# Broadcasting normalisation rows by DMA instead of by products, in a two-layer decoder trunk

## The diff under test

The 14 products on TensorE and the 14 copies on ScalarE go, with the waits around them. GpSimd issues one transfer for each row instead, which reads the row of 2 KB from DRAM once for each of the 128 partitions (256 KB written). Panels take turns in three slots, the third of which is the silu buffer, which phase "m" does not use. Rows 0 and 1 are loaded in "f0", row 2 at the start of "m", rows 3 to 5 when the normalisation of panel i - 3 is done, and the last norm's rows at the start of "f1". The bias rows still come by products.

```diff
--- before.py
+++ after.py
@@ -96,19 +96,6 @@
 
 ROW_AT = {"bias": 0, "ln_g": 2 * EJ, "ln_b": 3 * EJ, "final": 4 * EJ}
 ROWS = 32
-SPREAD = [("ln_g", 0, ("f0", "u", 2, "after")), ("ln_b", 0, ("f0", "u", 3, "after")),
-          ("ln_g", 1, ("f0", "u", 4, "after")), ("ln_b", 1, ("f0", "u", 5, "after"))]
-SPREAD += [("ln_g", 2, ("m", "u", 1, "in")), ("ln_b", 2, ("m", "u", 1, "after")),
-           ("ln_g", 3, ("m", "u", 2, "after")), ("ln_b", 3, ("m", "u", 3, "in")),
-           ("ln_g", 4, ("m", "u", 3, "after")), ("ln_b", 4, ("m", "u", 4, "in")),
-           ("ln_g", 5, ("m", "u", 4, "after")), ("ln_b", 5, ("m", "u", 5, "in")),
-           ("final", 0, ("f1", "d", 0, "after")), ("final", 1, ("f1", "d", 1, "after"))]
-SPREAD_OF = {(kind, i): n for n, (kind, i, _) in enumerate(SPREAD)}
-SPREAD_AT = {step: n for n, (_, _, step) in enumerate(SPREAD)}
-SPREAD_BEFORE = {phase: sum(step[0] in earlier for _, _, step in SPREAD)
-                 for phase, earlier in (("f0", ()), ("m", ("f0",)), ("f1", ("f0", "m")))}
-
-
 def pieces(j):
 
     found, at = [], 0
@@ -285,7 +272,6 @@
         row_stage = place("row_stage", PHASE_AT + 56 * KB, [3 * ROWS, BANK])
         row_parts = place("row_parts", PHASE_AT + 68 * KB, [P, BANK], FR)
         pick = place("pick", PHASE_AT + 70 * KB, [P, 2, ROWS])
-        row_pick = place("row_pick", PHASE_AT + 70 * KB + 256, [P, ROWS], FR)
         junk = place("junk", PHASE_AT + 48 * KB, [P, D])
 
         w_ld = [sem(f"w_ld_{s}") for s in range(RAW_SLOTS)]
@@ -326,9 +312,9 @@
                              "n_half", "n_ms", "n_rstd"))
         silu_done, hid_done, ht_turned, ht_hi_done, ht_lo_done = (
             sem(n) for n in ("silu_done", "hid_done", "ht_turned", "ht_hi_done", "ht_lo_done"))
-        rows_ld, row_hi_done, row_lo_done, rows_padded, row_picked, row_spread, row_kept = (
-            sem(n) for n in ("rows_ld", "row_hi_done", "row_lo_done", "rows_padded", "row_picked", "row_spread",
-                             "row_kept"))
+        rows_ld, row_hi_done, row_lo_done, rows_padded = (
+            sem(n) for n in ("rows_ld", "row_hi_done", "row_lo_done", "rows_padded"))
+        row_ld = [sem(f"row_ld_{slot}") for slot in range(3)]
         root_zero, root_made, root_turned, root_kept, bias_picked, biased = (
             sem(n) for n in ("root_zero", "root_made", "root_turned", "root_kept", "bias_picked", "biased"))
         gelu_done, v_stat, mv_done, v_ms, v_rstd = (
@@ -389,14 +375,13 @@
 
             if kind == "final":
                 return final_gain[:, half(i)]
-            return (ln_g if kind == "ln_g" else ln_b)[:, i % 2, :]
+            if i % 3 == 2:
+                return silu[:, 0 if kind == "ln_g" else 1, :]
+            return (ln_g if kind == "ln_g" else ln_b)[:, i % 3, :]
 
         def gated_bank(k):
 
             return 2 + (k % 4 if k < EJ else k % 2)
-
-        def wait_row(eng, kind, i):
-            eng.wait_ge(row_kept, SPREAD_OF[kind, i] + 1)
 
         def key_bank(i):
 
@@ -818,7 +803,8 @@
                     rows_half(u, parts, 1, False, at == len(rows) - 1)
                     if at == 0 and n < 4:
                         pe.wait_ge(h_added, 2 * n - 1)
-                        wait(pe, row_kept, SPREAD_BEFORE[MAIN[n - 1][0]])
+                        if n == 3:
+                            pe.wait_ge(root_kept, 1)
                         turn(n, 0, h)
 
             def mixed(u):
@@ -914,25 +900,8 @@
                                  vn_hi[:, j % 2, at:at + size], vn_lo[:, j % 2, at:at + size], True, True)
                 mm.then_inc(sp_ready, 1)
 
-            def spread(*step):
-
-                if step in SPREAD_AT:
-                    n = SPREAD_AT[step]
-                    if n == 0:
-                        pe.wait_ge(row_lo_done, 1)
-                        pe.wait_ge(rows_padded, 1)
-                        pe.wait_ge(row_picked, 1)
-                    kind, i, _ = SPREAD[n]
-                    row = ROW_AT[kind] + i
-                    wait(pe, row_kept, n)
-                    if n == SPREAD_BEFORE["m"]:
-                        pe.wait_ge(root_kept, 1)
-                    pe.matmul(ps[:, 7, :], row_pick[:, row:row + 1].to_broadcast([P, P]), row_parts[:, :], start=True,
-                              stop=True).then_inc(row_spread, 1)
-
             for phase, order in MAIN:
                 first_panels(phase, order)
-                spread(phase, *order[1], "after")
                 late = []
                 for item, j in order[2:]:
                     if item == "g":
@@ -946,7 +915,6 @@
                         if k >= 4:
                             pe.wait_ge(gelu_done, k - 3 if k < EJ else k - 1)
                         features_product(phase, st.units[phase, item, j], BANK, gated_bank(k), range(KT // 2))
-                        spread(phase, item, j, "in")
                         if k == 2:
                             bias_product(0, True)
                             bias_product(1, True)
@@ -971,7 +939,6 @@
                                 rows_half(u, parts, 0, False, u == st.ends[phase] - 1)
                             if item == "d2":
                                 rows_half(*late.pop(0), 1, False, False)
-                    spread(phase, item, j, "after")
                 second_halves(late, TURN[phase] + 1)
 
         @block.scalar
@@ -1220,18 +1187,6 @@
                 nc.scalar.activation(ht_hi[:, n % 2, 0:tiles, :], ps[:, 6, 0:tiles * P].rearrange(
                     "p (k t) -> p k t", t=P), ACT.Copy).then_inc(ht_hi_done, 1)
 
-            def keep_row(*step):
-
-                if step in SPREAD_AT:
-                    n = SPREAD_AT[step]
-                    kind, i, _ = SPREAD[n]
-                    if kind == "ln_g":
-                        wait(act, vn_scaled, i - 1)
-                    elif kind == "ln_b":
-                        wait(act, vn_shifted, i - 1)
-                    act.wait_ge(row_spread, n + 1)
-                    nc.scalar.activation(row_at(kind, i), ps[:, 7, :], ACT.Copy).then_inc(row_kept, 1)
-
             def pick_bias(k):
 
                 wait(act, biased, k - 3)
@@ -1259,12 +1214,8 @@
                 turn_hi(n, 1)
                 norm_square(n)
                 for item, j in order:
-                    if (phase, item, j, "in") in SPREAD_AT and (item, j) != ("u", 1):
-                        cuts(min(st.end(phase, item, j) + AHEAD - 1, st.ends[phase] + 2))
-                        keep_row(phase, item, j, "in")
                     if st.count(phase, item, j):
                         cuts(min(st.end(phase, item, j) + AHEAD, st.ends[phase] + 2))
-                    keep_row(phase, item, j, "after")
                     if item == "g":
                         act.wait_ge(unit_used, st.end(phase, item, j))
                         act.wait_ge(n_rstd, n)
@@ -1298,8 +1249,6 @@
                             act.wait_ge(vn_shifted, i + 1)
                             wait(act, sp_ready, i - 1)
                             nc.scalar.activation(vn_hi[:, i % 2, :], vt[:, i % 2, :], ACT.Copy).then_inc(vn_hi_done, 1)
-                            if i == 0:
-                                keep_row("m", "u", 1, "in")
             norm_square(4)
             act.wait_ge(n_rstd, 4)
             act.wait_ge(final_gained, 2)
@@ -1559,8 +1508,7 @@
                 nc.vector.bn_stats(vstat[:, j, :], v[:, half(j)]).then_inc(v_stat, 1)
 
             def normalise(i):
-                wait_row(dve, "ln_g", i)
-                wait_row(dve, "ln_b", i)
+                dve.wait_ge(row_ld[i % 3], 32 * (i // 3 + 1))
                 dve.wait_ge(v_rstd, 1)
                 wait(dve, vn_lo_done, i - 1)
                 nc.vector.scalar_tensor_tensor(out=vt[:, i % 2, :], in0=v[:, half(i)], scalar=mv[:, 0:1],
@@ -1664,7 +1612,7 @@
             for i in range(2):
                 if i:
                     add_residual(4, 1, st.total)
-                wait_row(dve, "final", i)
+                dve.wait_ge(row_ld[i], 64 + 16)
                 dve.wait_ge(h_added, 7 + i)
                 nc.vector.tensor_tensor(final_gain[:, half(i)], final_gain[:, half(i)], h[:, half(i)], ALU.mult
                                         ).then_inc(final_gained, 1)
@@ -1735,16 +1683,30 @@
                 pool.dma_start(row_stage[i * ROWS:(i + 1) * ROWS, :], dram["rows"]).then_inc(rows_ld, 16)
             pool.dma_start(pick[:, :, :], dram["pick"]).then_inc(rows_ld, 16)
             pool.dma_start(ws_raw[:, :, :], dram["ws"]).then_inc(ws_ld, 16)
+            def load_ln(i):
+                for kind in ("ln_g", "ln_b"):
+                    pool.dma_start(row_at(kind, i), dram["rows"][ROW_AT[kind] + i].partition_broadcast(P)
+                                   ).then_inc(row_ld[i % 3], 16)
+
             for phase, order in MAIN:
                 n = TURN[phase]
                 norm_root(n)
+                if phase == "m":
+                    pool.wait_ge(hid_done, FJ)
+                    load_ln(2)
```

(8 more changed lines are left out.)

## The computation

```python
def swiglu(h, w_gate, w_up, w_down):
    return (jax.nn.silu(h @ w_gate) * (h @ w_up)) @ w_down

def gmlp_mixer(h, w_in, b_in, ln_g, ln_b, w_s, b_s, w_out):
    z = jax.nn.gelu(h @ w_in + b_in)            # 1024 -> 6144
    u, v = z[..., :E], z[..., E:]               # E = 3072
    v = layer_norm(v, ln_g, ln_b)
    vc = v.reshape(B, S // C, C, G, E // G)     # C = 128, G = 8
    ws = w_s * jnp.tril(jnp.ones((C, C), dtype=w_s.dtype))
    sv = jnp.einsum('gts,bnsgc->bntgc', ws, vc) + b_s.T[None, None, :, :, None]
    return (u * sv.reshape(B, S, E)) @ w_out

def reference(x, ...):
    h = x
    for i in range(2):
        h = h + mixer_i(rms_norm(h, norm_mix[i]))        # gla, then gmlp
        h = h + swiglu(rms_norm(h, norm_ffn[i]), w_ffn_gate[i], w_ffn_up[i], w_ffn_down[i])
    return rms_norm(h, norm_final)
```

## Where the time went without the edit

| what | before |
|---|---|
| device time, two runs | 495.44 and 510.33 us (median 502.88) |
| profiled execution | 497.46 us |
| its span on the slowest core | 495.6 us (cores 488.2 to 495.6) |
| TensorE matmul busy | 478.6 us (97%) |
| VectorE busy | 400.5 us (81%) |
| ScalarE busy | 352.3 us (71%) |
| GpSimd busy | 58.3 us (12%) |
| moved by DMA | 136.92 MB |

### Its profile

One profiled execution on the slowest core, in us unless ns is written; L12 is line 12 of the kernel. 1 busy time (PEld: TensorE's weight loads), 2 busy tenths in 40 slices (PEclk: granted clock), 3 DMA queues, 4 the chain that ended last, 5 costly groups with the idle time before them and its releaser, 6 DMA issues.

```text
span 495.6 us, 6167 instructions; the slowest of 8 cores (488.2 to 495.6 us)
## 1 busy us (share of the span) xinstructions
PE 478.6 (97%) x2335; PEld 393.5 (79%) x2335; DVE 400.5 (81%) x384; ACT 352.3 (71%) x393; POOL 58.3 (12%) x60
## 2 busy tenths in 40 slices
PE   8895999999999999999999999999999999999995
PEld 3684888887889977888889888887887778888893
DVE  3568576765588579999989799999999899998873
ACT  3467678754953569977778699876878499877741
POOL 0105222213510005001002020200000020000000
PEclk9998999999999999999999999999999999999998
DMA  7992664436784299999999999999999999999911
GB/s 208 231 296 89 226 239 132 174 144 255 263 343 155 95 302 299 344 341 343 347 347 342 328 339 331 346 347 346 339 326 333 342 342 348 345 346 328 362 46 44
DMA packets 22734, 136.92 MB, mean 276 GB/s; under 512 B 2704, under 2 KB 3216, under 8 KB 8112
## 3 DMA queue, kind: packets, MB, share of 16 engines
q1 hardware_dynamic: 22432, 135.76, 80.3%
q0 software_dynamic: 272, 0.75, 0.5%
HBM read 135.98 MB, written 0.52 MB: 275 GB/s over the span
## 4 chain that ended last, share of the span: by engine, by line
PE 48%; issue 22%; DVE 17%; ACT 6%; DMA 5%; POOL 1%; SPq 1%; POOLq 0%; ACTq 0%; DVEq 0%
PE ps L462 14%; PE ps L464 14%; PE ps L463 14%; DVE low L442 11%; DMA raw<-w 3%; ACT high L437 3%; DMA xt_raw<-xt 2%; PE ps L747 1%; DVE vt L1566 1%; DVE vt L1569 1%; DVE vstat L1559 1%; DVE low L455 1%; DVE a_lo L1530 1%; PE ps L620 1%; PE ps L792 1%
## 5 line engine op out<-in xcount | busy, mean ns | idle before, releaser
L442 DVE TENSOR_TENSOR low<-raw,high 128x2048 fp32r<-128x2048 f32 x113 | 257.5, 2318 | 2.1 <-ACT high L437 2.0
L437 ACT ACTIVATE high<-raw 128x2048 fp32r<-128x2048 f32 x114 | 215.6, 1916 | 18.6 <-PE ps L464 18.2
L462 PE MATMUL ps<-high,a_hi 128*128 128x512 f32 (+1 forms) x352 | 137.0, 389 | 2.2 <-DVE low L455 1.7
L464 PE MATMUL ps<-high,a_lo 128*128 128x512 f32 (+1 forms) x352 | 133.9, 380 | 0.0
L463 PE MATMUL ps<-low,a_hi 128*128 128x512 f32 (+1 forms) x352 | 133.8, 380 | 0.0
L462 PEld LDWEIGHTS ps<-high,a_hi 128*128 128x128 f32 x352 | 66.2, 188 | 16.9 <-DVE low L442 2.6
L464 PEld LDWEIGHTS ps<-high,a_lo 128*128 128x128 f32 x352 | 66.2, 188 | 12.9
L463 PEld LDWEIGHTS ps<-low,a_hi 128*128 128x128 f32 x352 | 66.3, 188 | 12.0 <-issue 0.2
L462 PE MATMUL ps<-high,ht_hi 128*128 128x512 f32 x136 | 53.9, 397 | 0.6 <-DVE low L442 0.5
L464 PE MATMUL ps<-high,ht_lo 128*128 128x512 f32 x136 | 53.1, 390 | 0.0
L463 PE MATMUL ps<-low,ht_hi 128*128 128x512 f32 x136 | 53.0, 390 | 0.0
(11 more groups left out here) (188 smaller groups left out, 623.2 us busy)
## 6 DMA issues: line engine op xcount, KB each, us to landing
raw<-w SPq DMA_DIRECT2D x114, 1024.0 KB, 16.6
raw<-w SPq DMA_DIRECT2D x8, 512.0 KB, 14.0
xt_raw<-xt SPq DMA_DIRECT2D x7, 512.0 KB, 8.8
xr<-x SPq DMA_DIRECT2D x7, 512.0 KB, 3.4
xr<-x SPq DMA_DIRECT2D x7, 256.0 KB, 4.7
xt_raw<-xt SPq DMA_DIRECT2D x2, 256.0 KB, 6.7
h<-x SPq DMA_DIRECT2D x1, 512.0 KB, 12.2
mask_stage<-level_masks SPq DMA_DIRECT2D x1, 512.0 KB, 4.1
```

The source lines that it names most:

```text
L437: nc.scalar.activation(w_hi(u), w_raw(u), ACT.Copy).then_inc(hi_done, 1)
L442: nc.vector.tensor_tensor(w_lo(u), w_raw(u), f32(w_hi(u)), ALU.subtract).then_inc(lo_done, 1)
L462: pe.matmul(out, s_hi, m_hi, start=first, stop=False)
L464: return pe.matmul(out, s_lo, m_hi, start=False, stop=last)
```

## On the chip

The edit cost 3.9% of the run time.

The changed kernel takes 513.91 us (median of 11 runs, 510.59 to 517.5), the kernel before 495.83 us on the same chip (median of 10). The ratio is 1.0387, with a 95% interval of 1.0344 to 1.0429: slower by 18 to 19 us. The medians are over all runs, the ratio leaves out four of the ten runs of the kernel before, which were disturbed and took 510 to 553 us.

A forecast was written before the change was run, and what follows sets the result against it. DMA bounds the kernel: 10.8 us of row transfers delay the last weight unit to 483 to 486 us, plus 7 us of work; net 0 to 3 us over 495 to 497 us, so 499 us (491 to 508).

The forecast's parts named there:

- the binding resource: From 200 us on, the DMA engines carry the weight stream at 341 GB/s with no time free; the last weight unit's landing counts.
- the products are not cashed: Removing 14 TensorE products of 0.24 us, 3.4 us of the chain, was claimed to bring no gain in the end.
- The ring of twelve units thus takes in most of the added transfers: At the stream's end, twelve weight buffers were to absorb most of 10.8 us added DMA time, leaving 0 to 3 us.
- the tail behind it: After the last weight unit lands: a cut of 1.92 us, low part about 2.3, twelve matmuls of 0.23, 7 us in all.
- 10.8 us for the rows: DMA time for 14 added row transfers in the full stretch: 3.67 MB at 341 GB/s, delaying the last weight unit equally.
- the sentence on the other side: Normalisation rows land late via GpSimd's queue, VectorE waits before panels 3 to 5: about 511 us; slower by over 2%: 0.22.

## Looking back

### Why the prediction was wrong

The prediction gave 499 us, 491 to 508 us, and slower by over 2% a chance of 0.22. The changed kernel took 513.91 us against 495.83 us, with a ratio of 1.0387.

**The main cause.** 14 row transfers of 256 KB were added to a stretch in which the 16 DMA engines already had no free time, and the last 1 MB weight unit, which sets the end, comes later by about what the rows take. Shown from both sides: the transfers alone, added to the kernel before into a buffer nobody reads and with all its products kept, made it 1.0397 of itself; the changed kernel without the transfers took 0.9982 of the kernel before. Over the eight cores, the landings of the last 92 weight units took 302.4 us instead of 285.4, and the last one came 15.8 us later.

**Right: the binding resource.** The prediction named DMA as full from 200 us on. HBM Reference in the Trainium skill, section Specifications (TRN2), gives about 358 GB/s as what a core gets when both cores of a pair stream. The trace of the kernel before agrees roughly: 341 GB/s between 200 and 450 us, with the weight queue at 99.7% of the engines' time (queue, packets, MB, share):

```profile
q1 hardware_dynamic: 11685, 85.09, 99.7%
```

**Right: the products are not cashed.** The prediction put 3.4 us of products on the chain and held them worth nothing in the end. The kernel with products and copies gone and no transfers took 499.39 us against 500.5 us for the kernel before on that chip, 0.9982 of it (0.9948 to 1.0015).

**Wrong, the failed step: "The ring of twelve units thus takes in most of the added transfers".** The prediction let the last unit land 10.8 us later and then took the tail behind it as 7 us: a cut (ScalarE's copy of the unit's high part), the low part (VectorE's) and twelve matmuls. The kernel before has 14.6 us there, from its last cut at 474.95 us to the second addition of the residual at 489.53 us. So the prediction assumed that a late unit uses up 8 us of the lead that the cuts have over TensorE. Nearly none of it was used up: in the changed kernel the last cut starts at 490.02 us and the second addition at 503.91 us, 13.9 us later. The first two lines are of the kernel before (TensorE's first product of the panel that ScalarE copies right behind its last cut, and the second addition), the third is the second addition of the changed kernel:

```profile
480.87 0.40 PE L462 MATMUL ps<-high,ht_hi 128*128 128x512 f32 x1
489.53 0.69 DVE L1539 TENSOR_TENSOR h<-h,ps 128x512 f32<-128x512 f32 x1 [1.24 <-PE ps L464]
```

```profile
503.91 0.69 DVE L1488 TENSOR_TENSOR h<-h,ps 128x512 f32<-128x512 f32 x1 [1.24 <-PE ps L449]
```

As a mean of the eight cores, this tail is 12.7 to 13.8 us in every traced kernel, with the transfers and without. ScalarE in order of time shows what keeps TensorE behind:

```profile
487.59 1.92 ACT L422 ACTIVATE high<-raw 128x2048 fp32r<-128x2048 f32 x1 [0.53 <-DMA raw<-w]
490.02 1.92 ACT L422 ACTIVATE high<-raw 128x2048 fp32r<-128x2048 f32 x1 [0.51 <-DMA raw<-w]
491.84 0.46 ACT L1223 ACTIVATE silu<-ps,nrstd 128x256 f32<-128x256 f32 x1
492.19 0.59 ACT L1187 ACTIVATE ht_hi<-ps 128x512 fp32r<-128x512 f32 x1
```

and TensorE in order of time:

```profile
488.09 0.60 PE L891 MATMUL ps<-ident,hid 128*128 128x128 f32 x4
...
493.56 0.50 PE L447 MATMUL ps<-high,ht_hi 128*128 128x512 f32 x1 [2.01 <-DVE ht_lo L1528]
```

ScalarE works in its program's order, and there the cuts of units up to four ahead stand before the small steps of the present panel (512 features). TensorE has turned (transposed) the panel at 488.7 us; ScalarE copies it (ht_hi) at 492.19 us, after the cut of the last weight unit, and TensorE stands idle for 2.01 us. In both kernels 36 products, those of three units, remain from the first product of that panel on; the prediction counted twelve. A late unit thus holds up the units ahead of it too.

The tail adds up as follows. When the last cut started, TensorE had 5.9 us of other products before the first one of that panel in the kernel before, and 1.5 us in the changed kernel. So 4.4 us of lead were gone, but 2.0 us came back as idle time and 1.7 us as slower products: from the first product of that panel to the second addition it took 10.35 us (493.56 to 503.91 us) instead of 8.66 us (480.87 to 489.53 us). That second part is the clock: after those 2 us of idle time TensorE's granted clock averaged 0.73 of 2.4 GHz from 495 to 500 us, so a part of it ran at 1.2 GHz, where it was 1.00 in the same part of the kernel before (480 to 485 us).

In the whole span TensorE waited 8.5 us for the low part of a turned panel, where before it was under 1 us. Not all of that is the transfers' doing: without them it was still 3.8 us, on a chip where the kernel before takes 500.5 us. That the order of ScalarE's work keeps the tail long is read from the instructions and the trace; no run moved the small steps ahead of the cuts.

**Wrong: 10.8 us for the rows.** It is 3.67 MB at the weights' 341 GB/s. The rows took 5.4% of 275 us, 14.9 us of all engines, on the profiled core, and 13.9 us as a mean of the eight; the stretch of landings grew by 17.0 us. Side by side on one chip, the change took 512.82 us, and with a copy of the row in DRAM for each partition, same bytes and same queue, 506.34 us. So about 6.5 us of the loss come from reading one 2 KB row 128 times, of which the rows' own engine time explains 3.1 us (13.8 against 10.7 us); the other 12.4 us (506.34 against 493.95 us for the kernel before) are near what the bytes cost. Why reads of one place are slow no run shows. Between the engine time of the rows and the 17.0 us, 2 to 3 us stay open.

Both terms together: the prediction had the products end at 490 to 493 us, and the second addition started at 503.91 us, 11 to 14 us later; 499 us plus that is 510 to 513 us, and the profiled execution took 511.76 us.

**Wrong mechanism in the sentence on the other side.** It gave 511 us, by rows arriving late at VectorE. That the time came about is a coincidence, since the way did not: the rows landed 8 to 18 us after their issue, VectorE came to those of panel 3 20.5 us after, and no normalisation waited. The rows pushed others back and were themselves in time.

**The queue.** With every transfer still issued by GpSimd but to 16 partitions instead of 128, the kernel took 1.0005 of the kernel before. So it matters little that the rows have a queue of their own. DMA: Bandwidth & Descriptors in the Trainium skill, section Issuing engines are not separate DMA queues, says that transfers of all issuing engines run on the same 16 DMA engines and interleave. The trace agrees: from 250 to 275 us, when the first four rows came, the weight queue (q1) fell to 83.3% of the engines' time beside the rows' 18.0% (q0), where it had 99.9% in the kernel before. First the kernel before, then the changed one:

```profile
q1 hardware_dynamic: 1177, 8.56, 99.9%
```

```profile
q1 hardware_dynamic: 952, 6.91, 83.3%
q0 software_dynamic: 319, 1.05, 18.0%
```

**Where the time shows.** Each stage begins with a root on GpSimd for its norm. Between these roots, on the profiled cores, the first SwiGLU took 96.0 us (94.7 before), gMLP 123.0 (115.0), the second SwiGLU 98.7 (89.7). The second SwiGLU has only 2 of the 14 rows and lost as much as gMLP with its 8. This fits a debt that is carried along while the DMA engines have no free time, hidden at first by the units that lie ready, and paid at the end; no run moved rows from one stage to another to test it.

### What to carry to other kernels

Where the DMA engines are full to the end of a stream, price each added transfer at its engine time, and add all of it to the time: here 14 to 15 us of engine time became 18 to 19 us, and the ring of twelve buffers delayed the bill without reducing it. Take the tail behind the last unit from the trace of the kernel before (14.6 us here), and not from the work of one unit (7 us). Where one engine both cuts the stream ahead and does small steps for the panel at hand, in one order, a late unit also delays those steps, so the lead was no reserve here. An engine that is merely busy beside it, here TensorE with 14 products of 0.24 us, was the cheap place for the broadcast. If a row must be broadcast by DMA, count the written bytes, and try a source that is not one place. The time that an engine waits for the weights is no measure of the loss: with no transfers at all the cuts waited 25.8 us for them and the kernel was as fast as before.

### What the runs showed of the hardware

- Reading one 2 KB row of DRAM for 128 partitions is slower than reading 128 copies of it: 0.256 against 0.187 us for each 4 KB packet, 6.5 us over 14 rows. While the first four rows came, throughput fell to 190 to 216 GB/s for about 3 us.
- A weight unit's time from issue to landing rose from 17.7 to 27.0 us while the rate outside the row transfers stayed at one unit in 3.0 to 3.1 us. With twelve buffers that are reissued as they come free, the longer landing time told of a full stream that had lost its lead, not of a slower one; it was also 22.5 us without row transfers, in a kernel as fast as before.
- The spread between the first and the last of a unit's 16 landings grew in the course of a kernel from about 3 to about 7 us, on one chip, with row transfers and without. By itself it is no sign of the cause here.
